# Constant 256-column products into unread PSUM banks in the mixer stages of a two-layer DiT block

## What was changed

A helper `idle_products(n, b)` issues n products of the 128x128 identity (stationary) with 256 float32 columns of the constants, into a bank that nobody reads at that time. It is called: 16 times before the wait for the gate rows (mLSTM); 2 after each of the 8 mLSTM value steps; 1 after each attention value step with k >= 4, in layer 1 only; 16 before GLA's wait for its products; 1 after each GLA chunk product from the fifth on. Three waits that stood later in TensorE's stream, or whose like did, are added ahead of the first product into a bank that was read before (`gate_cols`, `m_hs`, `g_acopy`). In all that is 32 products a layer in mLSTM, 14 in layer 1's attention, 26 a layer in GLA. No other engine's stream changes.

```diff
--- before.py
+++ after.py
@@ -1733,6 +1733,11 @@
             ada_columns_0(-1, N_ADA // 2, None)
             pe.wait_ge(sm("mods"), 1)
 
+            def idle_products(n, b):
+
+                for _ in range(n):
+                    mm(bank[b][:, 0:256], ident, view(CS, 0, (1, 256)), start=True, stop=True)
+
             def gate_products(i):
                 for s in range(2):
                     for half in range(2):
@@ -1838,6 +1843,7 @@
                     ins.then_inc(sm("m_pv"), 1)
 
                 m_scores(0)
+                idle_products(16, 6)
                 pe.wait_ge(sm("gate_rows_ready"), l + 1)
                 m_stabiliser(0)
                 m_stabiliser(1)
@@ -1851,6 +1857,9 @@
                     if u + 2 < 8:
                         m_stabiliser(u + 2)
                     m_values(u)
+                    if u == 0:
+                        pe.wait_ge(sm("gate_cols"), l + 1)
+                    idle_products(2, 0)
                     if u % 2 and u < 7:
                         m_scores(u // 2 + 1)
 
@@ -1903,6 +1912,10 @@
                             ins = mm(bank[4 + b][:, 0:64], view(SC, APT + b * 512 + q * P, (1, P)),
                                      big(q, C_AV + (j // 2) * 64, 64), start=q == 0, stop=q == nk - 1)
                         ins.then_inc(sm("a_pv"), 1)
+                        if l and k >= 4:
+                            if k == 4:
+                                pe.wait_ge(sm("m_hs"), 8 * l + 7)
+                            idle_products(1, 6)
                     if l == 0 and ada_after(k - 2) is not None:
 
                         c1 = ada_after(k - 2)
@@ -1973,6 +1987,10 @@
                         pe.wait_ge(sm("g_st"), 14 * l + q - 3)
                     mm(bank[q % 4][:, 0:256], view(SC, GKT + d * 512 + (ch // 2) * P, (1, P), p0=p0, np_=64),
                        view(BIG, (ch // 2) * NIN + C_GV, (1, 256), p0=p0, np_=64), start=True, stop=True).then_inc(sm("g_kv"), 1)
+                    if q == 4:
+                        pe.wait_ge(sm("g_acopy"), 2 * l + 1)
+                    if q >= 4:
+                        idle_products(1, 4)
                 g_scores(1)
                 pe.wait_ge(sm("g_st"), 14 * (l + 1))
                 g_values(0)
```

## What the kernel has to compute

```python
for l in range(DEPTH):                                   # DEPTH = 2, all float32
    mod = (silu(c) @ w_ada[l] + b_ada[l]).reshape(b_, 6, d)
    h, hc = x * (1 + mod[:, 1]) + mod[:, 0], xc * (1 + modc[1]) + modc[0]
    pl, pc = h @ w_in[l], hc @ w_in[l]                   # split into the columns of the paths
    m_ctx, m_lat = bidirectional(mlstm_scan, ...)        # 4 heads of 64, gates per token
    a_lat = window_attention(ql, kl, vl, kc, vc, sink)   # 8 heads of 64, window 128, + context keys
    g_ctx, g_lat = bidirectional(gla_scan, ...)          # 4 heads, keys 32, values 64, chunks of 64
    mix = concatenate([mlstm_out, a_lat, gla_out]) @ w_out[l]
    x = layer_norm(ALPHA * x + mod[:, 2] * mix)
    x = layer_norm(ALPHA * x + mod[:, 5] * (swiglu if l == 0 else moe_swiglu)(...))
```

## Where the time went without the edit

| | before |
|---|---|
| median of 3 runs | 2644.33 us (2635.77 to 2656.56) |
| profiled execution, its own time | 2659.45 us |
| its span in the profile | 2657.6 us |
| mean granted TensorE clock | 0.882 |
| TensorE busy | 2345.0 us (88%) |
| VectorE busy | 1722.2 us (65%) |
| ScalarE busy | 1220.3 us (46%) |
| chain that ended last, by engine | PE 82%, DVE 9%, ACT 4%, DMA 3%, issue 2% |

### Profiler output for the unedited kernel

How to read it: one execution, slowest core, us unless ns; L and a number is a source line. 1 busy time by engine, 2 the same in 40 slices (tenths; PEclk the granted TensorE clock), 3 DMA queues, 4 the chain that set the end, 5 groups by cost and what they waited for, 6 DMA issues and landing times.

```text
span 2657.6 us, 27987 instructions
## 1 busy us (share of the span) xinstructions
PE 2345.0 (88%) x10381; PEld 1809.8 (68%) x10382; DVE 1722.2 (65%) x1890; ACT 1220.3 (46%) x1238; POOL 5.4 (0%) x17
## 2 busy tenths in 40 slices
PE   4698889767899999597977799999999999999995
PEld 1397555443688887495653577888888888888784
DVE  0323354533877776623543598898989888988886
ACT  0311433312222221423331477777777777776673
POOL 0000000000000000000000000000000000000000
PEclk8699577568899999796657799999999999999998
DMA  8522035102122222030000499999999999999894
GB/s 308 202 81 90 0 128 198 56 0 95 48 95 95 95 81 84 27 112 32 1 1 17 155 347 353 365 357 367 354 367 357 366 357 366 357 363 341 314 368 148
DMA packets 241576, 521.42 MB, mean 196 GB/s; under 512 B 11269, under 2 KB 46809, under 8 KB 241369
## 3 DMA queue, kind: packets, MB, share of 16 engines
q1 hardware_dynamic: 237360, 512.14, 54.2%
q10 hardware_dynamic: 4136, 8.22, 0.9%
HBM read 519.27 MB, written 1.05 MB: 196 GB/s over the span
## 4 chain that ended last, share of the span: by engine, by line
PE 82%; DVE 9%; ACT 4%; DMA 3%; issue 2%; ACTq 0%; SPq 0%; DVEq 0%
PE bank L2128 9%; PE bank L2129 9%; PE bank L2130 9%; PE bank L307 6%; PE bank L310 6%; PE bank L311 6%; PE bank L2157 4%; PE bank L2158 4%; PE bank L2159 4%; PE bank L1996 3%; PE bank L1836 2%; PE bank L1702 2%; DMA GW<-in_w_ada_dram 2%; PE bank L1878 2%; PE bank L1903 2%
## 5 line engine op out<-in xcount | busy, mean ns | idle before, releaser
L2129 PE MATMUL bank<-GW_hi_lo,SC_hi_lo 128*128 128x512 f32 x1008 | 398.5, 395 | 0.0
L1483 DVE TENSOR_TENSOR GW_hi_lo<-GW,HT_hi_lo 128x2048 fp32r<-128x2048 f32 x126 | 287.8, 2290 | 46.7 <-ACT HT_hi_lo L707 45.9
L311 PE MATMUL bank<-SC_hi_lo,HT_hi_lo 128*128 128x512 f32 (+4 forms) x736 | 275.0, 374 | 0.0
L707 ACT ACTIVATE HT_hi_lo<-GW 128x2048 fp32r<-128x2048 f32 x126 | 241.5, 1919 | 66.9 <-DMA GW<-in_moe_w_gu_dram 65.7
L2129 PEld LDWEIGHTS bank<-GW_hi_lo,SC_hi_lo 128*128 128x128 f32 x1008 | 190.4, 189 | 41.7
L2128 PE MATMUL bank<-HT_hi_lo,SC_hi_lo 128*128 128x512 f32 x504 | 201.4, 400 | 5.8 <-DVE SC_hi_lo L1509 4.4
L2130 PE MATMUL bank<-HT_hi_lo,SC_hi_lo 128*128 128x512 f32 x504 | 200.3, 398 | 0.0
L2158 PE MATMUL bank<-DW_hi_lo,SC_hi_lo 128*128 128x512 f32 x496 | 194.8, 393 | 0.0
L1483 DVE TENSOR_TENSOR GW_hi_lo<-GW,SC_hi_lo 128x2048 fp32r<-128x2048 f32 x63 | 144.3, 2291 | 23.6 <-ACT SC_hi_lo L707 23.5
L1489 DVE TENSOR_TENSOR DW_hi_lo<-DW,LNR_hi_lo 128x2048 fp32r<-128x2048 f32 x62 | 142.0, 2291 | 26.5 <-ACT LNR_hi_lo L717 25.4
L707 ACT ACTIVATE X_hi_lo<-GW 128x2048 fp32r<-128x2048 f32 x63 | 121.0, 1920 | 79.6 <-DMA GW<-in_moe_w_gu_dram 79.6
(11 more groups left out here) (338 smaller groups left out, 4714.1 us busy)
## 6 DMA issues: line engine op xcount, KB each, us to landing
GW<-in_moe_w_gu_dram SPq DMA_DIRECT2D x252, 1024.0 KB, 5.2
DW<-in_moe_w_down_dram SPq DMA_DIRECT2D x124, 1024.0 KB, 4.9
GW<-in_w_ada_dram SPq DMA_DIRECT2D x96, 512.0 KB, 5.8
GW<-in_ffn_w_gu_dram SPq DMA_DIRECT2D x44, 512.0 KB, 4.7
GW<-in_w_in_dram SPq DMA_DIRECT2D x40, 436.0 KB, 4.2
DW<-in_ffn_w_down_dram SPq DMA_DIRECT2D x11, 1024.0 KB, 4.9
GW<-in_w_out_dram SPq DMA_DIRECT2D x16, 512.0 KB, 4.7
GW<-in_w_in_dram SPq DMA_DIRECT2D x8, 428.0 KB, 4.1
```

Source lines behind the costliest of these rows:

```text
L311: out.append(nc.tensor.matmul(dst, ll, rh, start=False, stop=kt == KT - 1))
L707: A(e_hi(w, 4 * h, 4 * WC), view(*e_raw(w, 4 * h, 4 * WC)), ACT.Copy).then_inc(sm(f"ehi_{w}"), 1)
L1483: V.tensor_tensor(rview(*at), view(*at), e_hi(w, 4 * h, 4 * WC).bitcast(F32), ALU.subtract).then_inc(sm(f"elo_{w}"), 1)
L2129: mm(dst, xh, e_lo(w, kt), start=False, stop=False)
```

## Expected

The prediction took TensorE's granted clock to set much of the mixers' pace. Attention 13, GLA 9 and mLSTM 10 made about 32 us less, 2612 us, range 2568 to 2672; faster by over 1% had 0.50.

## Measured

Run time stayed within half a per cent, up by 0.40%.

The kernel with the change takes 2660.62 us (median of 20 executions, 2644.07 to 2676.91); the kernel before, measured beside it, 2648.85 us (2635.77 to 2657.01). The ratio is 1.0040, with a 95% interval of 1.0022 to 1.0058: 0.4% slower.

A forecast was written before the change was run, and what follows sets the result against it.

The forecast's parts named there:

- the low clock of the mixers: Mixers: TensorE's granted clock, fallen to 0.50, sets much of the pace; 65 us would go if it held everywhere.
- Layer 1's attention: Its last 8 steps, 5.2 us each at the low clock, would take about 3.5: 13 us less after added products.
- mLSTM: Both layers' mLSTM: the added products bring the clock back in a part of the stage, 10 us less.
- 0.93 us forecast for one product: Cost of one added product of 256 columns at the low clock; about 0.46 us at the high one.
- 30 us forecast for all if the clock stayed down: The 32 products between mLSTM steps, two layers, lie on the path: 30 us at the low clock, 15 at the high.
- strongest way to the other side: Clock stays at 0.50 despite the products; each adds 0.93 us, 30 in mLSTM, 10 in attention: 2680 us.
- four mLSTM heads at 5 us: Layer 1's mLSTM at the high clock: 5 us less a head, some 18 in four heads.
- GLA: GLA's values, half-clocked in both layers, may give 8 to 10 us; 9 in the sum.
- The sixteens: The groups of 16 products before mLSTM's and GLA's waits fall into waits and cost little.

## Looking back

### Why the prediction was wrong

The prediction took the low clock of the mixers for the cost that the products attack, and that is right where the products hold a clock that is there (layer 1's attention), but not where they have to bring it back. It gave three stages a gain (attention 13 us, GLA 9 us, mLSTM 10 us), and only the first came. The kernel took 2660.62 us for 2648.85, and the main cause is mLSTM: its added products were paid at 0.50 and cost 24.0 us.

**Layer 1's attention: right, and somewhat more.** The forecast was 13 us less; the stage went from 71.0 to 53.9 us, 17.1 us less. It enters at a clock of 1.00 and used to lose it midway behind a short wait. With one product a step TensorE is busy 52.30 of 54 us, and the clock held in the profiles of all three kernels that have these products. With them alone the kernel took 2632.92 us against 2648.95, ratio 0.9927 (0.9902 to 0.9952).

**mLSTM: this is the step that failed, and the main cause of the outcome.** The forecast had the clock come back in a part of the stage, 10 us less. In layer 0 it came back only behind the last step, and in layer 1 only within the last step: the stage was 13.2 us longer in layer 0 and 10.8 in layer 1, because each of its eight pairs of products adds 1.81 us to TensorE's work at 0.50 and the steps before the last get no shorter. The price was well sized (0.93 us forecast for one product, 0.905 measured; 30 us forecast for all if the clock stayed down, 24.0 measured, as a little of it fell into waits and into layer 1's last step). The sign of the stage was wrong, by 34 us. With these products taken out of the whole change, the ratio went from 1.0040 to 0.9977, about 17 us, and the stages were back at 99.6 and 80.9 us. The prediction named this case, all products paid at the low clock, as its strongest way to the other side; it should have been the likeliest for mLSTM, since the trace before already showed TensorE busy without a break at 0.50 for tens of microseconds (45.00 of 45 us in layer 1's attention). Two sums in it are slightly off and change nothing: four mLSTM heads at 5 us are 20 us, not 18, and that other way adds up to 2684 us (2644 + 30 + 10), not 2680.

Two questions lie behind it. Can products raise the clock in mLSTM? A burst of 16 behind the first step did, after 4 us. Does the clock then hold? It did not: at 1.00 TensorE ran ahead of ScalarE and VectorE, waited 2 us for them, and the clock was at 0.50 for the next 50 us. The stages took 111.1 and 92.0 us, no better than with pairs, and that kernel stood at 1.0065 (1.0043 to 1.0087). So here even a raised clock was not kept; that the wait for the other engines made it fall is argued from its place in the trace, not tested. The Trainium skill says in "TensorE: Matmul & The Clock Gate", section "What's actually happening", that the throttled state is the default and activity releases it. The burst agrees with that. The pairs show that being busy is not enough by itself: TensorE was busy 13.00 of 13 us in layer 1's mLSTM, at 0.50. Why the burst raised the clock and the busy steps with their pairs did not is left open: no run takes the two apart.

**GLA: wrong in sign, and by a mechanism that I had left out.** The forecast was 8 to 10 us less, and it put no cost on the 20 products between the chunk products. Over both layers it became 6.1 us more (+9.5 and -3.4), and the -3.4 is not GLA's own: with attention's products alone layer 1's GLA took 64.7 us, as it then begins at 1.00, against 64.3 in the whole change. The chunk products use 64 rows each and overlap: five in 2.88 us. With the chunk products' fillers alone, layer 0's GLA took 90.1 us for 84.6 and the kernel stood at 1.0007 (0.9986 to 1.0027). With added products of 64 rows in the free half, both started within 0.01 us and VectorE set the pace again; that kernel stood at 0.9990 (0.9969 to 1.0011). The Trainium skill says in "TensorE: Matmul & The Clock Gate", section "The mechanism", that a weight load overlaps a running product only when they use different row groups. The pairs with 128 rows fit it: each load began within 0.1 us of the end of the product before it. The "only" is not borne out: the sixteen 128-row products before mLSTM's steps followed each other at 0.224 us a record with a load of 0.19 us for each, so there the loads lay under products on the same rows. Why they don't in the mixed pairs these runs don't show. The value products that were to gain from a raised clock had it for 2 us in layer 1 and not at all in layer 0; TensorE waits 3.6 us before the first direction's and 4.6 us before the second's. With the added chunk products alone, the first direction's in layer 0 did run at 1.00, and the stage was 5.5 us longer all the same.

**The sixteens: right.** They lie in waits, and the products behind them start no later: in mLSTM of layer 0 the next one came 17.8 us into the stage, before and after. No kernel had them alone. They don't carry the clock across them either: in layer 0 they ended about 3 us before the next product was due, and the clock was 0.50 again when it ran.

**The sum.** Forecast: -13 - 9 - 10 = -32 us. The profiled executions: attention -17.1, mLSTM +24.0, GLA +6.1, the output projection +2.8 (+2.8 with attention's products alone, too), start and the rest of layer 0 -3.3: +12.5 us.

One point stays open. With mLSTM's step products alone the kernel came out even, 1.0009 (0.9988 to 1.0029), though mLSTM was 24 us longer: in its profile layer 1's attention, without products, kept 1.00 and took 51.2 us, where four other kernels without products there lost it midway. The mean clocks of its ten executions (0.887 to 0.895, before 0.879 to 0.890) speak against a single lucky execution. But with a burst behind mLSTM's first step, and the same pairs behind the others, that attention lost its clock again and took 68.9 us, so what decides it these runs don't settle. The gain that came with the steps would explain why the parts don't add up: alone, attention's products measured -0.7%, the steps +0.1% and GLA's chunks +0.1%, the whole +0.4%, since the gain in attention can be had only once. The gap between 0.9977 (the whole without mLSTM's pairs) and 0.9927 (attention's products alone) isn't assigned either.

### What to carry to other kernels

Filler products pay where a stage already runs at the high clock and would lose it in short waits; there they held it, for 0.49 us a product. Where the stage began at the low clock, as mLSTM did, each filler was simply added to the chain, 0.905 us each. Put the filler only where the trace shows a fall, give it the rows that the products around it leave free, and time each place alone: here one of five places earned 0.7%, and the whole came out 0.4% slower.

### What the runs showed of the hardware

- TensorE can be busy for all of a stretch and stay at the low clock: 45.00 of 45 us in layer 1's attention before, 21.00 of 21 in layer 0's chunk products after.
- The same instructions got either clock: GLA's chunk products with their fillers ran at 0.50 in layer 0 and at 1.00 in layer 1 of one execution.
- A 128-row product between 64-row products costs twice, for itself and for the overlap that it breaks: 1.15 us for a chunk product that took 0.58 us, both at 0.50. An added product of 64 rows in the free half starts within 0.01 us of it.
